# Reordering one product, one unit wait and nine low-part subtractions in a seven-product feed-forward loop

### What is the reference?

```python
def residual_update(x, h_m, attn, w_out, g_post_mix, g_pre_ffn, w_ffn_in, w_ffn_out, g_post_ffn):
    x = x + rmsnorm(jnp.concatenate([h_m, attn], axis=-1) @ w_out, g_post_mix)
    h = rmsnorm(x, g_pre_ffn)
    gate, up = jnp.split(h @ w_ffn_in, 2, axis=-1)
    return x + rmsnorm((jax.nn.silu(gate) * up) @ w_ffn_out, g_post_ffn)
```

### What was edited?

In a long round the last product with A22 and the third group (`wide(7, slots[A22], ...)`) moves from ahead of S1's product to between S1's and S4's; the wait for A22 itself goes, and the marks that free slots (`unit_used`) move along with the order, with the same counts. In a half round the waits for A11 and S3 give way to one wait for S2 at the start. On VectorE the nine low parts of the hidden activations (`lo`, `g_lo_part`) and the `g_ready` mark move from the gate round (four ahead of the chain, three behind its first addition, two behind its third) to the end of the up round that precedes it, all ahead of the gate round's chain.

```diff
--- before.py
+++ after.py
@@ -1363,16 +1363,15 @@
                     pe.wait_ge(a_out, A_OUT + 2 * (l * ROUNDS + r) + 1)
                     wide(0, slots[A12], h21, False, True, unit_used).then_inc(a_done, 1)
                     wide(6, slots[A12], h23, False, True).then_inc(c_done, 1)
-                    made_by(A22)
-                    wide(7, slots[A22], h23, False, True, unit_used).then_inc(c_done, 1)
                     made_by(S1)
                     if prologue:
                         pe.wait_ge(g_ready, G_READY + l * (4 + BODIES) + 3)
                     pe.wait_ge(x_out, X_OUT + 3 * (l * ROUNDS + r) + 1)
-                    wide(2, slots[S1], h_t1, False, True).then_inc(x_done, 1)
+                    wide(2, slots[S1], h_t1, False, True, unit_used).then_inc(x_done, 1)
+                    wide(7, slots[A22], h23, False, True, unit_used).then_inc(c_done, 1)
                     made_by(S4)
                     pe.wait_ge(x_out, X_OUT + 3 * (l * ROUNDS + r) + 2)
-                    wide(2, slots[S4], h22, False, True, unit_used).then_inc(x_done, 1)
+                    wide(2, slots[S4], h22, False, True).then_inc(x_done, 1)
                     if prologue:
                         pe.wait_ge(g_ready, G_READY + l * (4 + BODIES) + 4)
                     pe.wait_ge(y_out, Y_OUT + 2 * (l * ROUNDS + r) + 1)
@@ -1401,13 +1400,11 @@
                     def made_by(unit):
                         pe.wait_ge(unit_ready, l * MADE_ALL + made + unit + 1)
 
-                    made_by(A11)
+                    made_by(S2)
                     pe.wait_ge(a_out, A_OUT + 2 * (l * ROUNDS + r))
                     short(0, [(slots[A11], g_part_of(0, 0))], True, True, unit_used).then_inc(a_done, 1)
-                    made_by(S3)
                     pe.wait_ge(y_out, Y_OUT + 2 * (l * ROUNDS + r))
                     short(4, [(slots[S3], (GTH[1][:, :], GTL[1][:, :]))], True, True).then_inc(y_done, 1)
-                    made_by(S2)
                     pe.wait_ge(x_out, X_OUT + 3 * (l * ROUNDS + r))
                     short(2, [(slots[S2], (GTH[0][:, :], GTL[0][:, :]))], True, True, unit_used).then_inc(x_done, 1)
                     pe.wait_ge(c_out, 2 * (l * ROUNDS + r))
@@ -2643,35 +2640,18 @@
                     dve.tensor_tensor(c12, bank(2, TG), c12, ALU.add).then_inc(x_out, 1)
                     dve.drain()
 
+                def gate_round(b):
+
+                    r = l * ROUNDS + 1 + 4 * b
+                    c12, c21, c22 = unit_of(W2, 0, 1), unit_of(W2, 1, 0), unit_of(W2, 1, 1)
+                    chains(r, c12, c21, c22, lambda: None, lambda: None)
+                    dve.wait_ge(y_done, Y_DONE + 2 * r + 2)
+                    dve.tensor_tensor(c21, bank(4, TG), c21, ALU.add).then_inc(y_out, 1)
+
                 def g_lo_part(count, lo, src, hi):
 
                     dve.wait_ge(g_hi, G_HI + count)
                     return dve.tensor_tensor(lo, src, hi, ALU.subtract)
-
-                def gate_round(b):
-
-                    r = l * ROUNDS + 1 + 4 * b
-                    c12, c21, c22 = unit_of(W2, 0, 1), unit_of(W2, 1, 0), unit_of(W2, 1, 1)
-                    his = l * HIS_ALL + 4 + 9 * b
-                    lo = lambda count, j, n: g_lo_part(count, unit_of(RL, j, n), unit_of(RLF, j, n), unit_of(RH, j, n))
-
-                    def between():
-                        lo(his + 5, 0, 1)
-                        g_lo_part(his + 7, GTL[1][:, :], GTF[1][:, :], GTH[1][:, :])
-                        lo(his + 8, 1, 0)
-                        dve.drain()
-
-                    def behind():
-                        g_lo_part(his + 9, GTL[0][:, :], GTF[0][:, :], GTH[0][:, :])
-                        g_lo_part(his + 9, GTL[2][:, :], GTF[2][:, :], GTH[2][:, :])
-                        dve.drain().then_inc(g_ready, 1)
-                    lo(his + 1, 0, 0)
-                    lo(his + 2, 0, 2)
-                    lo(his + 3, 1, 1)
-                    lo(his + 4, 1, 2)
-                    chains(r, c12, c21, c22, between, behind)
-                    dve.wait_ge(y_done, Y_DONE + 2 * r + 2)
-                    dve.tensor_tensor(c21, bank(4, TG), c21, ALU.add).then_inc(y_out, 1)
 
                 def up_round(i, last=False):
 
@@ -2727,6 +2707,17 @@
                     dve.tensor_tensor(f(1, 0), f(1, 0), unit_of(W2, 1, 0), ALU.mult).then_inc(g_part, 1)
                     dve.drain()
                     dve.tensor_tensor(GTF[2][:, :], f(1, 0), GTF[0][:, :], ALU.subtract).then_inc(g_part, 1)
+                    lo(his + 1, 0, 0)
+                    lo(his + 2, 0, 2)
+                    lo(his + 3, 1, 1)
+                    lo(his + 4, 1, 2)
+                    lo(his + 5, 0, 1)
+                    g_lo_part(his + 7, GTL[1][:, :], GTF[1][:, :], GTH[1][:, :])
+                    lo(his + 8, 1, 0)
+                    dve.drain()
+                    g_lo_part(his + 9, GTL[0][:, :], GTF[0][:, :], GTH[0][:, :])
+                    g_lo_part(his + 9, GTL[2][:, :], GTF[2][:, :], GTH[2][:, :])
+                    dve.drain().then_inc(g_ready, 1)
 
                 def half_round(r, j):
```

### What did one profiled run look like?

How to read it: one execution, slowest core, us unless ns; L and a number is a source line. 1 busy time by engine, 2 the same in 40 slices (tenths; PEclk the granted TensorE clock), 3 DMA queues, 4 the chain that set the end, 5 groups by cost and what they waited for, 6 DMA issues and landing times.

```text
span 2965.0 us, 45894 instructions
## 1 busy us (share of the span) xinstructions
PE 2875.2 (97%) x17057; PEld 2657.5 (90%) x17057; DVE 1657.9 (56%) x2215; ACT 987.3 (33%) x1926; POOL 1441.4 (49%) x1132
## 2 busy tenths in 40 slices
PE   8999999999999999999899999999999999999998
PEld 8999977788999999999799998676989999999997
DVE  7433345546765566566782334356467556656666
ACT  4222244533233333333332223254231333333333
POOL 2223243233467777777422222332424777777771
PEclk9999999999999999999999999899999999999999
DMA  5122210021211111111322112100221111111113
GB/s 166 43 41 38 31 38 1 1 94 43 95 43 43 57 42 56 43 43 57 95 87 54 31 31 38 31 1 1 104 74 55 44 57 42 55 44 42 56 43 132
DMA packets 211566, 154.92 MB, mean 52 GB/s; under 512 B 40856, under 2 KB 195112, under 8 KB 210672
## 3 DMA queue, kind: packets, MB, share of 16 engines
q1 hardware_dynamic: 194304, 111.29, 14.2%
q10 hardware_dynamic: 17136, 41.89, 3.7%
HBM read 128.56 MB, written 24.59 MB: 52 GB/s over the span
## 4 chain that ended last, share of the span: by engine, by line
PE 31%; issue 26%; POOLq 22%; POOL 12%; DVE 5%; ACT 2%; DVEq 1%; ACTq 0%; DMA 0%
PE acc L772 7%; PE acc L776 7%; PE acc L775 7%; POOL slab_lo L692 5%; POOLq L709 3%; POOLq L699 3%; POOLq L704 2%; POOL slab_raw L710 2%; POOLq L713 2%; POOLq L716 2%; POOLq L719 2%; POOLq L722 2%; POOL small_lo L692 2%; POOLq L655 1%; POOLq L658 1%
## 5 line engine op out<-in xcount | busy, mean ns | idle before, releaser
L692 POOL TENSOR_TENSOR slab_lo<-slab_raw,slab_hi 128x512 fp32r<-128x512 f32 (+1 forms) x376 | 419.8, 1123 | 139.7 <-ACT slab_hi L1945 104.3
L557 POOL TENSOR_TENSOR slab_hi<-slab_raw,ones 128x1024 fp32r<-128x1024 f32 x63 | 123.4, 1959 | 682.4 <-PE acc L772 499.1
L772 PE MATMUL acc<-act_hi,slab_hi 128*128 128x352 f32 x1296 | 426.6, 329 | 8.1 <-ACT residual L1669 5.2
L776 PE MATMUL acc<-act_lo,slab_hi 128*128 128x352 f32 x1296 | 417.0, 322 | 0.0
L775 PE MATMUL acc<-act_hi,slab_lo 128*128 128x352 f32 x1296 | 415.9, 321 | 0.0
L1326 PE MATMUL acc<-act_hi,slab_hi 128*128 128x352 f32 x992 | 326.0, 329 | 24.5 <-DVE small_lo_f L2637 11.8
L1945 ACT ACTIVATE slab_hi<-slab_raw 128x512 fp32r<-128x512 f32 (+1 forms) x372 | 191.4, 543 | 391.3 <-DMA slab_raw<-in_w_ffn_in 155.6
L1330 PE MATMUL acc<-act_lo,slab_hi 128*128 128x352 f32 x992 | 318.3, 321 | 0.0
L1329 PE MATMUL acc<-act_hi,slab_lo 128*128 128x352 f32 x992 | 318.2, 321 | 0.0
L2737 DVE TENSOR_TENSOR branch<-acc,branch 128x704 f32<-128x704 f32 x288 | 256.8, 892 | 88.3 <-PE acc L1395 74.1
L692 POOL TENSOR_TENSOR small_lo<-slab_raw,small_hi 128x256 fp32r<-128x256 f32 (+1 forms) x224 | 221.1, 990 | 157.0 <-ACT small_hi L1945 118.8
(11 more groups left out here) (511 smaller groups left out, 7345.2 us busy)
## 6 DMA issues: line engine op xcount, KB each, us to landing
slab_raw<-in_w_ffn_in SPq DMA_DIRECT2D x152, 256.0 KB, 2.9
slab_raw<-in_w_in SPq DMA_DIRECT2D x40, 512.0 KB, 4.2
slab_raw<-in_w_ffn_out SPq DMA_DIRECT2D x80, 256.0 KB, 2.5
x_spill<-residual ACTq DMA_DIRECT2D x2, 4224.0 KB, 12.5
residual<-x_spill ACTq DMA_DIRECT2D x2, 4224.0 KB, 14.3
f_spill<-residual ACTq DMA_DIRECT2D x2, 4224.0 KB, 11.5
slab_raw<-in_w_out SPq DMA_DIRECT2D x16, 512.0 KB, 4.6
slab_raw<-in_w_ffn_in SPq DMA_DIRECT2D x12, 512.0 KB, 3.8
```

Of the source, the lines that this page charges most:

```text
L557: pool.tensor_tensor(hi, raw, ONES[:, 0:1].broadcast_to([P, SLAB]), ALU.mult)
L692: pool.tensor_tensor(lo, QUAD[q][:, c0:c1], hi, ALU.subtract).then_inc(unit_ready, 1)
L772: mm = pe.matmul(out, wh, HH[:, x], start=k == 0, stop=False)
L776: mm = pe.matmul(out, wh, HL[:, x], start=False, stop=k == KT - 1)
```

### What were the times without the change?

| | before |
|---|---|
| time, median of 3 runs (us) | 2964.97 (2960.01 to 2966.75) |
| profiled execution, its own time (us) | 2966.75 |
| its span (us) | 2965.0 |
| TensorE matmuls busy | 2875.2 us, 97% |
| VectorE busy | 1657.9 us, 56% |
| ScalarE busy | 987.3 us, 33% |
| GpSimd busy | 1441.4 us, 49% |
| TensorE clock granted, mean | 0.992 |

### What was expected?

TensorE was taken to set the end, busy 97% of the span. The terms -23 + 40 + 16 = +33 us gave 2998 us; the forecast was 2997 us, range 2973 to 3022 us.

### Faster or slower?

Change in run time: +3.0%.

| | before | after |
|---|---|---|
| time, median (us) | 2965.47 | 3056.10 (3046.68 to 3056.68, 4 runs) |
| profiled execution, its own time (us) | 2966.75 | 3057.72 |
| its span (us) | 2965.0 | 3055.9 |
| TensorE matmuls busy (us) | 2875.2 | 2922.1 |
| TensorE without a matmul (span less busy, us) | 89.8 | 133.8 |

The changed kernel is slower by 3.0% (ratio 1.0302, 95% interval 1.0279 to 1.0325). The number of matmuls is the same (17057). Of the 91 us by which the span grew, 44 are time without a matmul, and 47 are a longer busy time of TensorE for the same matmuls: idle time is only about half of the loss.

A forecast was written before the change was run, and what follows sets the result against it.

The forecast's parts named there:

- second addition hidden: Feed-forward long rounds: A22 product between S1 and S4 hides VectorE's second addition, removing nearly all 22.9 us of waits; -23 us.
- wait for the first addition: Gate rounds: S1 wanted one product earlier, first addition later behind five more low parts; 2.2 us in 18 rounds, 40 us.
- wait for S2's low part: Start of the second half round: TensorE waits for GpSimd's low part, 0.9 us with handover, 18 times, 16 us.
- clock behind the first wait: TensorE after the gate round's wait: clock full, waits too short to price a change of it; no term in the sum.
- The direction: Whole kernel: slower by over 0.2%, chance 0.87; within 0.2%, 0.06; faster by over 0.2%, 0.07.
- The saving: Long rounds: 37 waits of TensorE on the second addition, 22.9 us, nearly all go; -23 us.
- The case for a faster kernel: VectorE's nine low parts fall towards 0.5 us, first stall vanishes, second costs 12 us at most; about 2954 us, chance 0.07.

### Why was the prediction wrong: a stall that was seen but sized too small, and a clock that was priced at nothing?

**Main cause.** The time rose by 91 us, 77 of them in the two feed-forward loops, mainly because TensorE now waits 3.2 us for VectorE's first addition in each of 18 gate rounds, 57 us recorded, and then, in 17 of them, runs its next matmuls at half clock. The nine low parts ahead of the addition make it late, and that alone costs time; the A22 product behind S1 makes TensorE want it 1.9 us sooner and the wait longer (57.3 us in all instead of 35.2). With the product moved alone the kernel took 2925.1 us, 1.4% faster than before; with the low parts moved alone 3018.1 us, 1.6% slower; in the loops, where the change acts, the two alone gave -34 and +53 us, and both together +58 (with the half rounds' waits as before). The product's place is a gain by itself; once it is moved, moving the low parts too costs 92 us in the loops (1274.6 against 1182.8 us).

The account of the loops, from 1216.9 to 1294.3 us, and in the last row of the rest of the span:

| part | predicted | measured | from |
|---|---|---|---|
| second addition hidden | -23 | -34.1 | loops with the product moved alone |
| wait for the first addition | +40 | +62 | 57.3 recorded + 18 x 0.27 |
| wait for S2's low part | +16 | +17 | 12.1 recorded + 18 x 0.27 |
| clock behind the first wait | 0 | +32 | what is left of 77.4; filling the wait gave back 33.2 |
| outside the loops | 0 | +13.5 | spans less loops |

**The direction, and where it waits: right.** That five more low parts ahead of the first addition would outlast the time until S1 is wanted, and that the second half round would wait for S2's low part, came as forecast.

**The clock: the step that failed.** The prediction said that the waits were too short to price a change of the clock, and put it at nothing. The granted clock was 0.57 in the 4 us behind a wait of 3.14 us, and it fell in this way in 17 of 18 gate rounds; in the one left over the wait was 3.14 us as well, so its length alone doesn't decide. When the same wait was filled with 18 matmuls whose results nobody reads (0.24 us idle left in most rounds, 0.9 at most), the clock stayed at 1.00 and the loops took 33.2 us less although 324 matmuls were added. With the low parts moved alone, behind waits of 1.5 to 2.2 us, it fell in 8 of 18 rounds. This term, 32 us, is a third of the loss, and the largest part of the 58 us by which the forecast was short.

**The stall on the first addition: mechanism right, size too small.** Forecast 2.2 us a round; TensorE started S1 3.3 us later than the pitch of 0.16 us called for (1084.39 to 1087.69), and 0.1 us more went at the restart. The differences: the work from the first low part to the addition took 11.9 us (1075.25 to 1087.11) where the prediction's sum made it 11.2, mostly because VectorE stood 0.70 us ahead of the addition where a drain of 0.17 had been allowed; and VectorE's tail of the up round gained only 0.2 us on TensorE, where 0.5 to 0.6 had been taken off (from the first low part to the time when S1 is wanted are 1084.39 - 1075.25 = 9.1 us after, and 8.9 us before, where the next product started at 1055.11).

**The saving: too small by a third.** The idle time recorded in front of a matmul (0.62 us) was taken as the cost of the wait. Its removal brought 0.90 us for each long round.

**The case for a faster kernel: it didn't come.** The prediction's strongest rival to itself held that the low parts, run together, would meet less of GpSimd's work and fall to 0.5 us each. The first five took 7.80 us together, 1.56 each, as the first four had before (6.24 us). GpSimd was busy with its own tensor operations for 6.9 of the 8 us from 1075 to 1083. The Trainium skill, page "SBUF — State Buffer", section "Who interferes with whom", says that a `tensor_tensor` of VectorE with both inputs in SBUF contends with GpSimd's reads; the 1.56 us here against a shortest of 0.52 for the same shape agree, though no run took GpSimd's work away.

**Outside the loops.** The rest of the span, in code that no version changed, took 1748.1 us before and 1761.6 after. The traces show stretches at the lower clock in it, up to 38 us long, most of all in the attention part. In the six kernels profiled the rest took 1736.5, 1745.3, 1748.1, 1748.8, 1755.6 and 1761.6 us, and the time at the lower clock in it was, in the same order, 32, 46, 50, 60, 70 and 87 us: some half a microsecond was lost for each microsecond at the lower clock. So these 13.5 us, too, are time at the lower clock. In the changed kernel:

```profile
388.00:392.00 4.00, 4.00 (x43) 4.00 (x42) 3.97 (x4) 2.62 (x3) 1.64 (x2) 0.98 0.00 2
392.00:396.00 4.00, 3.96 (x15) 2.75 (x14) 3.51 (x4) 2.44 (x3) 3.71 (x4) 0.50 0.00 0
396.00:400.00 4.00, 4.00 (x12) 2.56 (x12) 0.00 (x0) 1.99 (x4) 3.48 (x4) 0.50 0.01 4
...
428.00:432.00 4.00, 4.00 (x16) 3.15 (x15) 1.35 (x3) 0.70 (x3) 0.00 (x0) 0.83 0.00 0
```

The kernel before shows such a stretch at 1857 to 1881 us, in the second layer, and none at this place; with the product moved alone none was longer than some 10 us. The kernel before varied by itself, too, between 2960.7 us at a clock of 0.993 and 2976.4 us at 0.987. So these 13.5 us may be the run's and not the change's, but that isn't shown: all runs of the changed kernel lay at clocks of 0.973 to 0.978, the four profiled kernels with the low parts moved all have a stretch near 390 us, 20 to 38 us long, and the two without have none there. What sets it off was not tried.

### What carries over to other kernels?

Where one engine is busy all the time, work that another engine does for later is best put behind the result that the busy one waits for next, even if it fits on average: list what stands ahead of each handed-over result and when it is wanted, round by round. When two changes shift the same hand-over from both sides, price them together. And price a wait of TensorE of 2 to 3 us with the half-clock stretch that can follow it (here 1.6 to 1.9 us for each fall) and with the restart (0.3 us), not with its idle time alone.

### What did the runs show of the hardware?

- A wait of TensorE that the trace records as 0.62 us cost 0.90 us of time (34.1 us for 38 long rounds, read from the loops with the product moved alone). With 0.27 us added to each recorded wait, the loops of the changed kernel with 18 matmuls in each of the 18 waits come out to 0.1 us, against the kernel before: -34.1 + 12.1 + 5.4 + 34 x 0.27 + 18 x 2.87 (the 18 added matmuls) = +44.2, measured +44.2 us.
- Behind idle times of 2.8 to 3.8 us the clock fell from 2.4 to 1.2 GHz in 17 of 18 rounds (in 18 of 18 with the half rounds' waits put back), behind 1.5 to 2.2 us in 8 of 18 and nearly in turn, though idle times of 2.12 us stand on both sides; behind 0.2 to 0.9 us in none. A fall cost 1.6 to 1.9 us (13 us for 8 falls, 32 for 17).
- It was also low for 38 us, from 392 to 429 us, with matmul records covering 3.4 to 4.0 of every 4 us; the same instructions ran at the full clock there in the kernel before and with the product moved alone.
